# Delta rule: inverses of 64x64 blocks in five levels and six units, in place of 32x32 blocks in four levels and a joining step

## What was changed

- The delta phase keeps 64x64 matrices, 48 on each half of the partitions. Products of the two halves sit on opposite corners of the array. There are five levels above the first and no joining step; `whole` and the assembling are gone.
- The 48 matrices are cut into six units of 8. A step k is one unit at one level, and TensorE runs X of step k, then Z of step k - 1.
- The two decay tables of 32-wide blocks become one table of 64-wide blocks in two halves. GpSimd no longer adds a mask; ScalarE bounds the difference with Relu before the exponential. The scores use the causal table once.
- The loads of bias rows and of cache pages wait for steps of the levels.

The diff, cut to its core:

```diff
-def load_block_rows(eng, m, of_group, to, signal):
-    for g in range(4):
-        line = m.rows_dram[of_group(g)].rearrange("n t -> (n t)").unsqueeze(0)
-        eng.dma_start(to[g * SUB:(g + 1) * SUB].rearrange("p n t -> p (n t)"),
-                      line.to_broadcast([SUB, NMAT * SUB])).then_inc(signal, 16)
+def load_rows(eng, m, e, to, signal):
+    for p in range(2):
+        line = m.rows_dram[p, e * NMAT // 2:(e + 1) * NMAT // 2].rearrange("n t -> (n t)").unsqueeze(0)
+        eng.dma_start(to[p * HD:(p + 1) * HD].rearrange("p n t -> p (n t)"),
+                      line.to_broadcast([HD, NMAT // 2 * HD])).then_inc(signal, 16)
...
+                def decay_of_half(e):
+                    act.wait_ge(decay_diff, e + 1)
+                    act.activation(m.decay[e][:], m.decay[e][:], ACT.Relu, scale=-1.0).then_inc(decay_bound, 1)
+                    act.wait_ge(decay_bound, e + 1)
+                    act.activation(m.decay[e][:], m.decay[e][:], ACT.Exp, scale=-1.0).then_inc(decay_exp, 1)
...
+        UNITS, EACH = 6, NMAT // 6
+        ORDER = (0, 3, 1, 4, 2, 5)
...
             def _(sp):
                 for h in range(H):
+                    sp.wait_ge(t_added, 4 * h + 3)
                     load_bias(sp, m, h, m.bias[h], m.bias_in[h])
...
                 for g in range(NPAGE):
+                    pool.wait_ge(t_added, 3 * g + 1)
                     gather_page(pool, m, m.cache_k, g, m.s_keys[:, g], m.keys_in)
-
-                for v in range(2):
-                    pool.wait_ge(t_added, nth(LEVELS + 1, v))
...
+                for k in range(STEPS):
+                    act.wait_ge(x_done, k + 1)
+                    act.copy(columns(x, k % UNITS), ps[:, k % 4]).then_inc(x_copied, 1)
...
+                def first_level(n):
+                    dve.wait_ge(gram_done, n + 1)
+                    dve.tensor_tensor(lt(n), by_unit(n), lt(n), ALU.mult).then_inc(lt_done, 1)
+                    dve.wait_ge(lt_done, n + 1)
+                    dve.wait_ge(started, n + 1)
+                    dve.copy_predicated(unit(inv_t, n), over(0), lt(n)).then_inc(masked, 1)
+                    dve.wait_ge(masked, n + 1)
+                    dve.transpose(columns(inv, n), columns(inv_t, n)).then_inc(begun, 1)
+
+                def add_level(k):
+                    dve.wait_ge(z_done, k + 1)
+                    dve.copy_predicated(unit(inv, k % UNITS), over(k // UNITS + 1), by_unit(4 + k % 4)).then_inc(t_added, 1)
+
+                def turn_level(k):
+                    dve.wait_ge(t_added, k + 1)
+                    dve.transpose(columns(inv_t, k % UNITS), columns(inv, k % UNITS)).then_inc(t_turned, 1)
...
+                for n in range(UNITS):
+                    first_level(n)
+                for k in range(STEPS):
+                    add_level(k)
+                    if k < STEPS - UNITS:
+                        turn_level(k)
...
-                for g in range(4):
-                    a = g % 2
-                    last = dve.tensor_tensor(qk[group(g), :, :, a * SUB:(a + 1) * SUB], seen(g, a), m.own_decay[group(g), 0], ALU.mult)
-                for g in (0, 2):
-                    last = dve.tensor_tensor(qk[group(g), :, :, SUB:HD], seen(g, 1), m.own_decay[group(g), 1], ALU.mult)
-                last.then_inc(qk_done, 1)
+                dve.tensor_tensor(qk[:].rearrange("p e i t -> p e (i t)"), ps[:, 0:2, 0:DW // 2],
+                                  m.own_decay[:].rearrange("p e i t -> p e (i t)"), ALU.mult).then_inc(qk_done, 1)
...
-                def lower_times_t(lv, v):
-                    pe.wait_ge(t_added, nth(lv, v))
-                    for u in (v, v + 2):
-                        for j in range(12):
-                            for g in range(4):
-                                last = pe.matmul(ps[group(g), bank_of(u), j * SUB:(j + 1) * SUB], lt[group(g), 12 * u + j],
-                                                 inv[group(g), 12 * u + j], start=True, stop=True)
+                def lower_times_t(k):
+                    n = k % UNITS
+                    if k < UNITS:
+                        pe.wait_ge(begun, n + 1)
+                    else:
+                        pe.wait_ge(t_added, k - UNITS + 1)
+                    if k >= 4:
+                        pe.wait_ge(x_copied, k - 3)
+                    for j in range(EACH):
+                        for p in range(2):
+                            last = pe.matmul(ps[half(p), k % 4, j * HD:(j + 1) * HD], lt(n)[half(p), j], unit(inv, n)[half(p), j],
+                                             start=True, stop=True)
                     last.then_inc(x_done, 1)
...
+                def t_times_x(k):
+                    n = k % UNITS
+                    pe.wait_ge(x_copied, k + 1)
+                    if k >= UNITS:
+                        pe.wait_ge(t_turned, k - UNITS + 1)
+                    if k < 2:
+                        pe.wait_ge(lt_done, k + 5)
+                    if k >= 4:
+                        pe.wait_ge(t_added, k - 3)
+                    for j in range(EACH):
+                        for p in range(2):
+                            last = pe.matmul(ps[half(p), 4 + k % 4, j * HD:(j + 1) * HD], unit(inv_t, n)[half(p), j],
+                                             unit(x, n)[half(p), j], start=True, stop=True)
                     last.then_inc(z_done, 1)
...
-                for lv in range(1, LEVELS + 1):
-                    for v in range(2):
-                        lower_times_t(lv, v)
-                    for v in range(2):
-                        t_times_x(lv, v)
-                for v in range(2):
-                    between_times_t(v)
-                for v in range(2):
-                    t_times_between(v)
+                for n in range(0, UNITS, 2):
+                    gram(n, n + 1)
+                for k in range(STEPS):
+                    lower_times_t(k)
+                    if k > 0:
+                        t_times_x(k - 1)
+                t_times_x(STEPS - 1)
                 q_gram()
```

More of the change, by code:

```diff
@@ L142, in constants @@
     m.halves = put("halves", [P, 4, P])
-    m.blocks = put("blocks", [P, 3, P])
+    m.blocks = put("blocks", [P, 8, HD])
     m.causal = put("causal", [P, P])
@@ L165, in constants @@
     m.totals = put("totals", [P, NC, 2, PAIRS])
-    m.own_decay = put("own_decay", [P, 2, 2, PAIRS, SUB])
+    m.own_decay = put("own_decay", [P, 2, PAIRS, HD])
     m.s_logf = put("s_logf", [P, NPAGE, H])
@@ L679, in _ @@
                         sp.wait_ge(m.rows_stored, 16)
-                        load_block_rows(sp, m, lambda g: g, m.diag_decay, m.diag_in)
+                        load_rows(sp, m, 0, m.decay[0], m.decay_in[0])
                         load_own_rows(sp, m, m.own_rows, m.own_rows_in)
@@ L685, in _ @@
                         sp.wait_ge(b_stored, 16 * 2)
-                        load_block_rows(sp, m, lambda g: g // 2 * 2 + 1, m.off_decay, m.off_in)
+                        load_rows(sp, m, 1, m.decay[1], m.decay_in[1])
                 sp.wait_ge(m.c_stored, 16)
@@ L714, in off_differences @@
[L714 to L728, removed]
+                over_block = lambda v, e: v[:, e * NMAT // 2:(e + 1) * NMAT // 2].unsqueeze(2).broadcast_to([P, NMAT // 2, HD])
@@ new lines, in differences, with weigh_decay @@
+                def differences(e):
+                    pool.wait_ge(cums_copied, 2)
+                    pool.wait_ge(m.decay_in[e], 32)
+                    pool.tensor_tensor(m.decay[e][:], m.decay[e][:], over_block(m.cums, e), ALU.subtract).then_inc(decay_diff, 1)
+                def weigh_decay(e):
+                    pool.wait_ge(decay_exp, e + 1)
+                    pool.tensor_tensor(m.decay[e][:], m.decay[e][:], over_block(m.less_beta, e), ALU.mult).then_inc(decay_done, 1)
+                    pool.wait_ge(decay_done, 2 * e + 1)
+                    causal = m.blocks[:, CAUSAL].unsqueeze(1).broadcast_to([P, PAIRS, HD])
+                    pool.tensor_tensor(m.own_decay[:, e], m.decay[e][:, PAIRS * (NC - 1):], causal, ALU.mult).then_inc(decay_done, 1)
@@ L1151, in _ @@
                         dve.wait_ge(cum_exps, 1)
-                        dve.memset(m.first_cums[:], 0.0).then_inc(cums_copied, 1)
                         dve.tensor_scalar(m.less_beta[:], m.beta[:], -1.0, None, ALU.mult).then_inc(cums_copied, 1)
                         dve.tensor_tensor(m.beta_late[:], m.beta[:], m.exps[:, 1], ALU.mult).then_inc(beta_late_done, 1)
[L1155 to L1160, removed]
+                        dve.tensor_copy(m.cums[:], sums_of[:, 0:NMAT]).then_inc(cums_copied, 1)
+                        dve.wait_ge(cums_copied, 2)
+                        dve.sem_inc(emptied_dve, 1)
                     if s in (14, 15):
@@ L1207, in first_delta_tensors @@
     at = nc.alloc_sbuf_tensor_at
[L1208 to L1213, removed]
+    half_of_blocks = [P, NMAT // 2, HD]
```

(136 more changed lines are left out.)

131 lines of the change are left out of this document (19 added, 112 removed).

## The computation

```python
C = DELTA_CHUNK                      # 64
gcum = jnp.cumsum(gc, axis=-1)
decay = jnp.exp(jnp.where(causal, gcum[..., :, None] - gcum[..., None, :], -jnp.inf))
kb = kc * bc[..., None]
lower = jnp.where(strict, jnp.einsum('nbhid,nbhjd->nbhij', kb, kc) * decay, 0.0)
tmat = lax.linalg.triangular_solve(lower + eye, eye, left_side=True, lower=True, unit_diagonal=True)
u = tmat @ (vc * bc[..., None])
w = tmat @ (kb * jnp.exp(gcum)[..., None])
qk = jnp.where(causal, jnp.einsum('nbhid,nbhjd->nbhij', qc, kc) * decay, 0.0)
...
v_new = u_i - w_i @ S
o_i = (q_i * jnp.exp(g_i)) @ S + qk_i @ v_new
S = S * jnp.exp(g_last) + (k_i * jnp.exp(g_last - g_i)).T @ v_new
```

## The kernel as it stood

| | |
|---|---|
| median of 3 runs | 643.08 us (642.03 to 644.1) |
| the profiled execution | 641.57 us |
| its span on the slowest core | 639.7 us |
| PE busy over the span | 529.4 us (83%), 7907 matmul records |
| DVE, ACT, POOL busy | 239.6, 155.1, 137.4 us |
| mean granted clock of the 8 cores | 0.819 to 0.845 |

### One profiled run, no edit

One profiled execution on the slowest core, in us unless ns is written; L12 is line 12 of the kernel. 1 busy time (PEld: TensorE's weight loads), 2 busy tenths in 40 slices (PEclk: granted clock), 3 DMA queues, 4 the chain that ended last, 5 costly groups with the idle time before them and its releaser, 6 DMA issues. The chain is left out here.

```text
span 639.7 us, 17321 instructions; the slowest of 8 cores (624.0 to 639.7 us)
## 1 busy us (share of the span) xinstructions
PE 529.4 (83%) x7907; PEld 497.0 (78%) x7907; DVE 239.6 (37%) x514; ACT 155.1 (24%) x274; POOL 137.4 (21%) x119
## 2 busy tenths in 40 slices
PE   1999899999997999344555577977998999999993
PEld 1899599999987999244454477844798899999993
DVE  3764418455367913141122135635340531111113
ACT  3553533033043136300000013433301210000002
POOL 0440485211112627620000131238000000000000
PEclk9999955999996999555555557997857999999997
DMA  8570143111115240530000000047007999999300
GB/s 218 190 187 2 29 123 88 53 34 33 34 37 130 73 109 15 177 125 4 4 5 4 4 4 3 3 138 267 12 0 178 300 312 302 308 311 352 143 1 33
DMA packets 61265, 69.47 MB, mean 109 GB/s; under 512 B 6995, under 2 KB 53632, under 8 KB 61189
## 3 DMA queue, kind: packets, MB, share of 16 engines
q1 hardware_dynamic: 58603, 63.73, 33.4%
q0 software_dynamic: 2288, 4.16, 2.5%
q10 hardware_dynamic: 302, 0.49, 0.2%
HBM read 67.13 MB, written 1.31 MB: 107 GB/s over the span
## 5 line engine op out<-in xcount | busy, mean ns | idle before, releaser
L873 PE MATMUL pc_main<-h_hi,in_whi 128*128 128x342 f32 (+1 forms) x320 | 84.8, 338 | 3.5 <-DVE full L1064 3.4
L873 PE MATMUL pc_main<-h_lo,in_whi 128*128 128x342 f32 (+1 forms) x320 | 82.9, 332 | 0.0
L873 PE MATMUL pc_main<-h_hi,in_wlo 128*128 128x342 f32 (+1 forms) x320 | 82.8, 332 | 0.0
L2171 PE MATMUL mf_ps<-mf_h,st_raw 128*128 128x129 f32 x672 | 76.7, 274 | 0.0
L2171 PEld LDWEIGHTS mf_ps<-mf_h,st_raw 128*128 128x128 f32 x672 | 75.8, 191 | 0.0
L699 POOL TENSOR_TENSOR in_wlo<-in_raw,in_whi 128x1024 fp32r<-128x1024 f32 x21 | 51.0, 2434 | 111.3 <-ACT in_whi L886 111.2
L873 PEld LDWEIGHTS pc_main<-h_hi,in_whi 128*128 128x128 f32 x320 | 64.1, 217 | 4.5 <-issue 3.7
L873 PEld LDWEIGHTS pc_main<-h_lo,in_whi 128*128 128x128 f32 x320 | 64.8, 216 | 0.2 <-issue 0.2
L873 PEld LDWEIGHTS pc_main<-h_hi,in_wlo 128*128 128x128 f32 x320 | 64.7, 216 | 0.0
L1505 PE MATMUL dl_ps<-dl_x,dl_inv_t 32*32 32x32 f32 x1536 | 24.3, 236 | 21.8 <-issue 21.8
L1491 PE MATMUL dl_ps<-dl_inv,diag_decay 32*32 32x32 f32 x1536 | 24.2, 236 | 20.3 <-issue 20.3
(11 more groups left out here) (431 smaller groups left out, 860.4 us busy)
## 6 DMA issues: line engine op xcount, KB each, us to landing
in_raw<-in_w_in SPq DMA_DIRECT2D x22, 512.0 KB, 3.9
st_raw<-in_w_gate SPq DMA_DIRECT2D x11, 1024.0 KB, 14.2
st_raw<-in_w_up SPq DMA_DIRECT2D x11, 1024.0 KB, 16.4
st_raw<-in_w_down SPq DMA_DIRECT2D x11, 1024.0 KB, 14.5
ld_x<-in_x_rows SPq DMA_DIRECT2D x8, 512.0 KB, 6.4
st_raw<-in_w_out SPq DMA_DIRECT2D x4, 1024.0 KB, 9.3
bias<-c_rows SPq DMA_DIRECT2D x6, 512.0 KB, 9.8
wv_raw<-in_w_in SPq DMA_DIRECT2D x8, 195.0 KB, 8.7
```

Source lines behind the costliest of these rows:

```text
L873: last = pe.matmul(main[s % 2][:, g, 0:width], a[s % len(a)][:, k], c[:, k, cols], start=(k == 0 and n == 0), stop=(k == KD - 1 and n == 2))
L2171: mm = pe.matmul(ps[:, bank, f * TOK:(f + 1) * TOK], st.raw[n][:, k, f * P:(f + 1) * P], h2[:, k], start=(k == 0), stop=(k == KD - 1))
```

## Measured

Run time went down by 9.0%.

The kernel after takes 585.17 us (median of 4 runs, 583.67 to 591.23) against 643.59 us for the kernel before in the same comparison (642.03 to 646.53): ratio 0.9105, 95% interval 0.9033 to 0.9177, so 58.4 us less. The forecast was 603 us.

The account below looks back on a forecast made before the run. The prediction took the number of TensorE instructions, some 28 ns a record, to bound the 123.2 us stretch. It expected 87 us there, 36 less; with 5 us from the tail and 1 us lost, net 40 us less: 603 us, range 586 to 628.

Parts of the forecast that it names:

- The low clock, 17 us: In the levels: ten steps before the clock rises, at 57 instead of 28 ns for each record, adding 17 us.
- forecast sum of 87 us for the stretch: From first Gram product to end of inverses: 14, 54, 17 and 2 us summed to 87, 36 less than before.
- That the clock would rise: In the levels: without idle between bursts, the granted clock rises from 0.5 some steps in, giving 28 ns a record.
- The rival that the prediction named: In the levels: clock stays 0.5, 1920 records take 109 us, kernel about 646 us; slower by over 0.3% had chance 0.05.
- Gram products and first passes, 14 us: Start of the stretch: Gram products and VectorE's first six passes, in part ahead of the products, take 14 us.
- The 1920 records of the levels, 54 us: In the levels: 30 steps of two half steps of 32 records, at 28 ns each, take 54 us.
- VectorE hidden behind TensorE: In the levels: VectorE needs about 1.4 us a step and hides under TensorE's 1.8 us.
- Interference of the loads: In the stretch: the paced loads cost 2 us.
- The tail, 5 us: Stage's tail after the inverses: one mask product instead of six on quarters and a faster clock give 5 us.
- The longer decay preparation, 1 us: Decay preparation: one ScalarE pass more on each half and one GpSimd pass less cost about 1 us.

## Looking back

### Why the prediction missed

The forecast was 603 us with a range of 586 to 628 us; 585.17 us were measured. Fewer matmul records as the source of the gain was right, and so was a rise of the clock; one term of the sum was far too large.

**What sets the gain.** The kernel before spends 123.2 us on Gram products and inverses with 4032 matmul records, and the kernel after spends 69.4 us with 2112. The pace of a record hardly differs: 88.3 us for 3072 records in the four 32-wide levels, 28.7 ns each, and 29.1 ns in the 64-wide levels. So the main cause of the 58.4 us is the number of records, nearly halved at the same pace, a pace that the new products reach only at the granted clock 1.00: 1920 records fewer at 28.7 ns are 55 us, beside 53.8 us measured in this stretch. Two different limits gave that pace, and that they are nearly equal is a coincidence of these two kernels. Before, it is the supply of instructions: blocks of 128 records came 3.68 us apart with 1.93 us of work in each, and in the joining step, whose blocks hold 3.62 us of work, still 3.99 us apart. Nor do columns count: when the X products of that kernel were cut to half their columns, a level took 22.0 us as before. After, it is TensorE itself: with 0.69 us a step given to run ahead in, 32 records still took 0.93 us, and where the clock fell during the same code, the pace fell with it, from 348 records in 10 us to 193.

**The low clock, 17 us, is the step that failed.** The prediction reckoned that ten of the thirty steps would run at clock 0.50 before it rose, at 57 ns a record. In the trace after, clock 1.00 is there from 263.7 us, when the 192 Gram records have run back to back for 4.9 us, and only two half steps (a half step is the 32 records of X or of Z of one unit; 270.2 to 273.6 us) fall to 0.50: 3.4 us for what takes 1.9 us later, so 1.5 us and not 17. (The prediction's own product, ten steps of 64 records at 29 ns, is 18.6 us and not 17.) Put at 1.5 us, the forecast sum of 87 us for the stretch becomes 71.5, beside 69.4 measured, and 603 us becomes about 587.5.

**That the clock would rise** was called for, and it was needed. Where the products of the new levels were narrowed to 32 columns, one core did 348 records in 10 us at clock 1.00 and 193 at 0.50, and its stretch took 98.0 us; with each product split in two, the clock stayed at 0.50 through all but the first few us of the levels, a record took 53.3 ns and the stretch 208.5 us for 3840 records. An estimate from these rows: the 1792 records from 273.6 us on would take 95.5 us at 53.3 ns each in place of 54.7 us, and the stretch 110 us beside 123.2. At the low clock half the records bring only some 13 us. The rival that the prediction named, the clock held at 0.50 for 646 us, did not come, and it was priced too high: it took 57 ns for a record, from a row whose records in fact start 53.3 ns apart, and 16 us for what stands before them. With 41 us more in the stretch and 1.3 us more behind it (5.6 us in place of 4.3 where the products were split), the estimate is about 627 us.

**Gram products and first passes, 14 us** were 9.5 us: from 258.9 to 273.6 us it is 14.7 us, less 3.7 us for the four half steps that ran in it and less the 1.5 us of low clock. The Gram products themselves took 4.9 us for 192 records at clock 0.53. **The 1920 records of the levels, 54 us,** were 55.8 us at 0.93 us for a half step. With 2.6 us for the loads (below) the terms are 9.5 + 55.8 + 1.5 + 2.6 = 69.4 us. **VectorE hidden behind TensorE** held: 7.22 of 10.00 us busy in the levels, 1.44 us a step as against 1.4 forecast. It held because of the staggered half steps: with Z right behind X, a step took 2.77 us in place of 1.86 and the stretch 94.2 us in place of 69.4.

**Interference of the loads** was put at 2 us. For the paced loads that is about right: the 56 half steps from 273.6 to 328.3 us take 0.98 us each where those without a stall take 0.93, 2.6 us in all. What the prediction left out is what pacing saves. With the same loads issued at the start of the phase, TensorE stood up to 4.24 us in the middle of the Gram products, and the stretch grew by 6 to 9 us on four of eight cores. In the kernel before, whose loads start with the phase, 384 Gram records took 15.8 us on the profiled core; at the 28.7 ns of its levels they would have taken 11.0 (an estimate), so some 5 of the 53.8 us may be due to the paced loads. The kernel before with paced loads was not run.

**The tail, 5 us,** was 3.2 us: from the last product of the inverses to the first product with the keys 7.4 us before, 4.2 us after. **The longer decay preparation, 1 us,** held: the first Gram record comes 1.0 us later in the median of the cores. 53.8 + 3.2 - 1.0 is 56.0 of the 58.4 us; of the other 2.4 us 0.9 lie behind the first product with the keys (244.3 us from there to the end before, 243.4 after, medians of the cores), and the rest was not traced and lies within what the slowest core differs from run to run (583.67 to 591.23 us).

Not tried: the 32-wide levels at clock 1.00. That a faster clock would have brought them nothing is argued, from their gaps and from the joining step, and not shown.

### What to carry to other kernels

Where a stage of small matmuls shows bursts of equal count with idle time put down to issue between them, count the instructions: fewer and larger products help even if they do more arithmetic, and narrower ones do not. Then ask what pace the larger products will run at for each level of the clock, since here half the records brought 54 us at 2.4 GHz and would have brought some 13 at 1.2 GHz, by the estimate above. Keep bulk loads out of such a stage, or pace them through it, and put independent work between a product and the one that needs its copy.

### What the runs showed that was not expected

- Opposite corners use half of what 64x64 products can do. The Gram products, which go through all four corners in turn, took 4.93 us for 192 records at clock 0.53, 25.7 ns each; products on two corners took 53.3 ns at 0.50. In the kernel before, 128 records of 32x32 products on four partition groups took 1.93 us and 127 on two of them 3.62 us, both at 0.50. The Trainium skill, "TensorEngine Tiling (Array Packing)", section "Available Configurations", lists four tiles for 64x64, and this pace agrees with it.
- A 64-row product of 32 columns cost as much as one of 64: 53.3 ns at clock 0.50, 28 against 30 ns at 1.00.
- A TensorE that is busy all the time is not always granted clock 1.00: 20.00 of 20.00 us busy at 0.50 with the split products.
